# A three-mixer decoder with a routed mixture of experts: the two experts per token found by VectorE's list of eight, one more weight buffer, and a reordered layer

## What was changed

The two experts of a token are found in other instructions. Before, a maximum was compared with all values, and of equal ones the first was found by a minimum over indices, three times over. After, `match_replace` replaces the first occurrence of each wanted value by a marker, and `max` gives the eight largest values of a row, of which two are used. The separate one-hot rows of the first and second expert are made later, behind the exponentials of the gates. Besides:

- A new tile `spare` gives slot 3 of odd pairs a place of its own; in the second layer `streams` now serves slot 4.
- Loads for experts are issued earlier: one behind the ninth weight unit, four behind the last use of the mixer's outputs, the others behind the output projection. The order of waits within a pair's turn is changed.
- In the cross-attention, memory values are copied behind the first group of exponentials, and one copy moves from VectorE to ScalarE. The last turned quarter of the tokens is drained in two halves, by ScalarE and VectorE.
- The final norm's roots are taken for both halves of the tokens at once, and its second half is scaled on ScalarE, after a multiplication by the gain on VectorE.
- Some semaphores are merged, and the scratch space for dynamic DMA is set to 1024 bytes.

```diff
+FOUND, UNMET = 2e38, 3e38
...
+LEADS = [4] * 3 + [3] * 3 + [2] * 3 + [1] * 3
...
+        spare = sb("spare", [P, 4096])
...
-            return dense[:, s, :] if s < 3 else eslot(s)
+            return dense[:, s, :] if s < 3 else spare[:, :] if s == 3 else eslot(s)
 
         def last_odd_slot(s):
 
-            return streams[:, :, :].rearrange("p s c -> p (s c)") if s == 3 else odd_slot(s)
+            return streams[:, :, :].rearrange("p s c -> p (s c)") if s == 4 else odd_slot(s)
 
         def odd_of(l):
             return last_odd_slot if l == DEPTH - 1 else odd_slot
 
         def odd_apart(l, s):
-            return s < 3 or l == DEPTH - 1 and s == 3
+            return s < 4 or l == DEPTH - 1 and s == 4
...
-                for u in range(3, 12):
+                for u in range(3, 9):
                     load_unit(u)
+                load_of(3, 3, True)
+                for u in range(9, 12):
+                    load_unit(u)
+                wait_drained(sp, l, "av")
+                bank_full(sp, l, "o7")
+                alone(sp)
+                for s in (1, 3, 4, 5):
+                    load_of(s % 2, s)
                 bank_full(sp, l, "wo3")
                 alone(sp)
-                for s in range(1, 6):
-                    load_of(s % 2, s)
+                load_of(0, 2)
+                load_of(2, 0, True)
+                load_of(3, 1, True)
                 bank_full(sp, l, "memv")
                 alone(sp)
                 load_of(0, 0)
-
-                load_of(2, 0, True)
-                load_of(3, 1, True)
                 bank_full(sp, l, LAST_USE[11])
                 alone(sp)
                 load_of(2, 2, True)
-                ahead = int(odd_apart(l, 3))
+                ahead = int(odd_apart(l, 4))
                 if ahead:
                     sp.wait_ge(ev("memG_ring"), l)
                     bank_full(sp, l, "rt")
                     alone(sp)
-                    load_of(3, 3, True)
+                    load_of(2, 4, True)
...
-                    load_expert((t + ahead) % PAIRS, 3, odd != (ahead == 1))
+                    load_expert((t + 1) % PAIRS, 3, not odd)
+
+                def large_down(t, odd, it):
+
+                    sp.wait_ge(efilled[5], it * 2 - 1)
+                    alone(sp)
+                    load_expert((t + ahead) % PAIRS, 4, odd != (ahead == 1))
 
                 def down(t, odd, it):
                     sp.wait_ge(efilled[4], it * 2 - 1)
                     alone(sp)
                     load_expert(t % PAIRS, 5, odd)
-                    sp.wait_ge(efilled[5], it * 2 - 1)
-                    alone(sp)
-                    load_expert(t % PAIRS, 4, odd)
+                    if not ahead:
+                        large_down(t, odd, it)
 
                 def turn(t, odd, it, lead):
 
                     if lead == 0:
-                        if not ahead:
-                            other_rows(t, odd, it)
                         down(t, odd, it)
                     small_rows(t, odd, it)
                     if lead == 1:
-                        if not ahead:
-                            other_rows(t, odd, it)
                         down(t, odd, it)
                     large_rows(t, odd, it)
-                    if lead >= 2 and not ahead:
-                        other_rows(t, odd, it)
                     if lead == 2:
                         down(t, odd, it)
                     large_other_rows(t, odd, it)
                     if lead == 3:
                         down(t, odd, it)
-                    if ahead:
-                        other_rows(t, odd, it)
+                    other_rows(t, odd, it)
                     if lead == 4:
                         down(t, odd, it)
+                    if ahead:
+                        large_down(t, odd, it)
 
                 for t in range(1, 1 + STEPS_AHEAD):
-                    turn(t, t % 2 == 1, t, LEADS[l][t - 1])
+                    turn(t, t % 2 == 1, t, LEADS[t - 1])
...
-                    for d in range(4):
-                        k = 4 * j + d
-                        ins = pe.transpose(bk[:, d * P:(d + 1) * P], h[:, 1, k * P:(k + 1) * P], ident)
-                    bank_done(ins, f"zT{2 + j}")
+                    for use, d0, d1 in (("zT2", 0, 4),) if j == 0 else (("zT3", 0, 2), ("zT4", 2, 4)):
+                        bk = bank_free(pe, l, use)
+                        for d in range(d0, d1):
+                            k = 4 * j + d
+                            ins = pe.transpose(bk[:, (d - d0) * P:(d - d0 + 1) * P], h[:, 1, k * P:(k + 1) * P], ident)
+                        bank_done(ins, use)
...
+                exps(NN)
                 bk = bank_full(act, l, "memv")
                 for tt in range(2):
                     ins = copy(memv[:, tt, :], bk[:, tt * 256:(tt + 1) * 256], mem_rs[:, tt:tt + 1])
                 bank_drained(ins, "memv")
-                exps(NN)
                 keep_queries(1)
                 keep_pT(NN)
+                bank_drained(drain("xo0", [(coT[:, :, 0:P], lambda b: two(b[:, 0:256]), 1.0)]), "xo0")
...
-                turned("z", G_FFN, 1)
+                turned("z", G_FFN, 1, 2)
...
-                act.activation(xhat[:, tt, :], h[:, tt, :], ACT.Square,
+                act.activation(dense[:, tt, 0:D], h[:, tt, :], ACT.Square,
                                accum_out=ssq[:, tt:tt + 1]).then_inc(ev(f"squares{tt}_final"), 1)
+            act.wait_ge(ev("root_final"), 1)
+            act.activation(xhat[:, 1, :], xhat[:, 1, :], ACT.Identity,
+                           scale=rs[:, 1:2]).then_inc(ev("out1_ready"), 1)
...
+                link(V.memset(r_want, UNMET))
...
-                def first_of_max(best, vals, iota, n, onehot):
-
-                    link(V.tensor_tensor(onehot, vals, bc(best.unsqueeze(2), 2, n), EQ))
-                    link(V.tensor_tensor(onehot, onehot, bc(iota.unsqueeze(1), 2, n), MUL))
-                    link(V.tensor_reduce(r_min, onehot, AX, MIN))
-                    link(V.tensor_tensor(onehot, bc(iota.unsqueeze(1), 2, n), bc(r_min.unsqueeze(2), 2, n), EQ))
-
-                link(V.tensor_reduce(r_mg, lg, AX, MAX))
-                first_of_max(r_mg, lg, iota_g, 4, r_g1)
-
-                link(V.tensor_scalar(r_in.rearrange("p t (g e) -> p t g e", g=4), bc(r_g1.unsqueeze(3), 2, 4, 8),
-                                     1e30, -1e30, MUL, ADD))
+                def first_found(out_ap, wanted, values):
+                    for tt in range(2):
+                        ins = V.match_replace(out_ap[:, tt, :], wanted[:, tt, :], values[:, tt, :], FOUND)
+                    return ins
+
+                link(V.tensor_reduce(r_want[:, :, 0], lg, AX, MAX))
+                link(first_found(r_g8, r_want, rl[:, :, 0:8]))
+                link(V.tensor_scalar(r_in.rearrange("p t (g e) -> p t g e", g=4), bc(r_g8[:, :, 0:4].unsqueeze(3), 2, 4, 8),
+                                     FOUND, -1e30, NE, MUL))
+                V.tensor_tensor(rlog[:, :, 0:4], lg, bc(r_want[:, :, 0:1], 2, 4), SUB)
                 link(V.tensor_tensor(le, le, r_in, ADD))
-                link(V.tensor_reduce(r_e1, le, AX, MAX))
-                first_of_max(r_e1, le, iota_e, 32, r_o1)
-                link(V.scalar_tensor_tensor(r_in, r_o1, -1e30, le, MUL, ADD))
-                link(V.tensor_reduce(r_e2, r_in, AX, MAX))
-                first_of_max(r_e2, r_in, iota_e, 32, r_o2)
-                V.tensor_tensor(chosen_b[:, :, :], r_o1, r_o2, ADD).then_inc(ev("chosen"), 1)
-
-                V.tensor_tensor(rlog[:, :, 0:4], lg, bc(r_mg.unsqueeze(2), 2, 4), SUB)
-                V.tensor_tensor(rlog[:, :, 4], r_e2, r_e1, SUB).then_inc(ev("route_in"), 1)
+                for tt in range(2):
+                    ins = V.max(r_top8[:, tt, :], le[:, tt, :])
+                link(ins)
+                link(V.tensor_copy(r_want[:, :, 0:2], r_top8[:, :, 0:2]))
+                link(first_found(r_in, r_want, le))
+                V.tensor_scalar(chosen_b[:, :, :], r_in, FOUND, None, EQ).then_inc(ev("chosen"), 1)
+                V.tensor_tensor(rlog[:, :, 4], r_top8[:, :, 1], r_top8[:, :, 0], SUB).then_inc(ev("route_in"), 1)
...
+                link(V.memset(r_want[:, :, 1:2], UNMET))
+                link(first_found(r_o1, r_want, le))
+                link(V.tensor_scalar(r_o1, r_o1, FOUND, None, EQ))
+                link(V.tensor_tensor(r_o2, chosen_b[:, :, :], r_o1, SUB))
...
+            V.tensor_tensor(xhat[:, 1, :], h[:, 1, :], gain_row, MUL)
             for tt in range(2):
                 dve.wait_ge(ev(f"squares{tt}_final"), 1)
-                setup.link(inverse_root(setup.link, rs[:, tt:tt + 1], ssq[:, tt:tt + 1], 1.0 / D))
-                V.scalar_tensor_tensor(xhat[:, tt, :], h[:, tt, :], rs[:, tt:tt + 1], gain_row, MUL,
-                                       MUL).then_inc(ev("out_ready"), 1)
+            inverse_root(setup.link, rs, ssq, 1.0 / D).then_inc(ev("root_final"), 1)
```

(61 more changed lines are left out.)

## What the kernel has to compute

```python
def hier_moe(xn, w_rg, b_rg, w_re, b_re, w_gu, w_dn):
    ...
    lg = jnp.dot(xf, w_rg).astype(jnp.float32) + b_rg.astype(jnp.float32)
    p_grp = jax.nn.softmax(lg, axis=-1)
    grp = jnp.argmax(lg, axis=-1)
    ...
    le = jnp.take_along_axis(le, grp[:, None, None], axis=1)[:, 0]
    top_p, top_e = lax.top_k(jax.nn.softmax(le, axis=-1), EXPERT_TOP_K)
    gate = p_grp_sel * top_p / jnp.sum(top_p, axis=-1, keepdims=True)
    ...
    gu = lax.ragged_dot(xs, w_gu, sizes)
    g_, u_ = jnp.split(gu, 2, axis=-1)
    ys = lax.ragged_dot(jax.nn.silu(g_) * u_, w_dn, sizes)
```

## Baseline

| what | value |
|---|---|
| median of three runs | 1358.72 us (1358.48 to 1359.0) |
| the profiled execution's own time | 1357.6 us |
| its span in the profile | 1355.6 us |
| TensorE busy | 1214.8 us (90%) |
| VectorE busy | 482.4 us (36%) |
| ScalarE busy | 244.9 us (18%) |
| bytes moved | 455.28 MB, mean 336 GB/s |
| mean granted TensorE clock | 0.971 |

### Its profile

How to read it: one execution, slowest core, us unless ns; L and a number is a source line. 1 busy time by engine, 2 the same in 40 slices (tenths; PEclk the granted TensorE clock), 3 DMA queues, 4 the chain that set the end, 5 groups by cost and what they waited for, 6 DMA issues and landing times.

```text
span 1355.6 us, 26062 instructions
## 1 busy us (share of the span) xinstructions
PE 1214.8 (90%) x10680; PEld 720.0 (53%) x10680; DVE 482.4 (36%) x1096; ACT 244.9 (18%) x569; POOL 77.5 (6%) x104
## 2 busy tenths in 40 slices
PE   7999997998898898899899999979999899898995
PEld 6878664444444344344488885644444444343442
DVE  4276436322322232222243663352322232222323
ACT  3013223111111111111120222321111111111111
POOL 0221300100000000000031130000000000000000
PEclk9999997999999999999999999979999999899998
DMA  8331357999999999999944113889999999999993
GB/s 363 110 146 63 125 242 316 401 427 429 428 428 429 427 430 428 428 429 427 417 168 158 35 63 125 356 348 430 426 428 430 427 429 428 428 429 427 429 429 147
DMA packets 33268, 455.28 MB, mean 336 GB/s; under 512 B 3776, under 2 KB 4160, under 8 KB 5312
## 3 DMA queue, kind: packets, MB, share of 16 engines
q1 hardware_dynamic: 33216, 454.59, 80.0%
HBM read 453.53 MB, written 1.05 MB: 335 GB/s over the span
## 4 chain that ended last, share of the span: by engine, by line
PE 63%; DMA 28%; DVE 4%; issue 2%; ACT 2%; SPq 1%; DVEq 0%; ACTq 0%
PE bank L517 61%; DMA share<-in_w_dn 27%; DVE rest L1890 1%; PE bank L747 1%; PE bank L576 1%; ACT rest L1296 1%; SPq L393 1%; DMA share<-in_mem 1%; PE bank L1053 0%; DVE h L1510 0%; ACT streams L1209 0%; ACT rest L1209 0%; PE bank L525 0%; DVE share L1584 0%; PE bank L1045 0%
## 5 line engine op out<-in xcount | busy, mean ns | idle before, releaser
L517 PE MATMUL bank<-share,rest 128*32 128x512 f32 (+1 forms) x2432 | 274.7, 533 | 52.2 <-DMA share<-in_w_dn 38.2
L517 PE MATMUL bank<-dense,rest 128*32 128x256 f32 (+2 forms) x1824 | 187.2, 474 | 8.9 <-DMA share<-in_w_gu 5.9
L517 PEld LDWEIGHTS bank<-share,rest 128*32 128x32 f32 x2432 | 99.7, 114 | 152.5 <-issue 119.4
L517 PE MATMUL bank<-ring,rest 128*32 128x256 f32 (+1 forms) x1792 | 175.5, 479 | 2.8 <-DVE rest L1841 1.8
L517 PE MATMUL bank<-streams,dense 128*128 128x256 f32 (+2 forms) x992 | 166.2, 341 | 1.8 <-ACT streams L1140 1.8
L517 PEld LDWEIGHTS bank<-streams,dense 128*128 128x128 f32 (+1 forms) x992 | 144.3, 177 | 19.1 <-issue 3.5
L517 PE MATMUL bank<-rest 96*128 96x512 f32 (+1 forms) x288 | 122.0, 579 | 34.2 <-DVE rest L1890 34.2
L517 PEld LDWEIGHTS bank<-rest,xhat 128*128 128x128 f32 x1056 | 126.1, 196 | 42.7 <-issue 42.7
L517 PE MATMUL bank<-rest,xhat 128*128 128x96 f32 x1056 | 137.0, 284 | 2.6 <-DVE rest L1799 2.6
L517 PEld LDWEIGHTS bank<-dense,rest 128*32 128x32 f32 (+1 forms) x1824 | 68.2, 111 | 115.9 <-issue 85.6
L517 PEld LDWEIGHTS bank<-ring,rest 128*32 128x32 f32 x1792 | 62.8, 111 | 105.0 <-issue 82.1
(11 more groups left out here) (241 smaller groups left out, 970.8 us busy)
## 6 DMA issues: line engine op xcount, KB each, us to landing
share<-in_w_dn SPq DMA_DIRECT2D x64, 2048.0 KB, 18.6
ring<-in_w_gu SPq DMA_DIRECT2D x48, 2048.0 KB, 20.6
dense<-in_w_gu SPq DMA_DIRECT2D x48, 2048.0 KB, 23.8
share<-in_w_gu SPq DMA_DIRECT2D x24, 2048.0 KB, 21.5
dense<-in_w_units SPq DMA_DIRECT2D x18, 2048.0 KB, 9.4
streams<-in_w_gu SPq DMA_DIRECT2D x8, 2048.0 KB, 27.0
dense<-in_w_units SPq DMA_DIRECT2D x4, 1024.0 KB, 6.0
dense<-in_w_units SPq DMA_DIRECT2D x2, 1184.0 KB, 5.6
```

Of the source, the lines that this page charges most:

```text
L517: return pe.matmul(out_ap, lhsT=lhsT, rhs=rhs, start=start, stop=stop, skip_group_check=True)
```

## Timing with the edit

The kernel now needs 1.2% less time.

| | before | after |
|---|---|---|
| median | 1358.86 us (4 runs) | 1342.35 us (4 runs, 1341.19 to 1342.84) |
| ratio, 95% interval | | 0.9877, 0.986 to 0.9894 |
| span of the profiled execution | 1355.6 us | 1340.8 us |
| bytes moved | 455.28 MB | 455.28 MB, mean 340 GB/s |
| the experts' down-projection weights in the chain of waits | 27% | 22% |

A forecast was written before the change was run, and what follows sets the result against it. Weight transfers filling the DMA engines at 427 GB/s were taken to bound the expert loops. Savings of 8.6 us per layer, 17.2 us in two, plus about 1.8 us at the end: 1358.7 - 19.0, about 1340 us, range 1331 to 1350.

The forecast's parts named there:

- the reorderings: Ahead of the router in each layer: moving the memory-value copy (0.84 us) and other reorderings saves 1.5 us together.
- the final norm: At the kernel's end: two output scalings, 2.97 us apart, done on two engines, save about 1.8 us.
- one transfer less is owed when the loop starts: In each layer's expert loop: a further buffer holds one more transfer beforehand, saving 4.9 us per layer.
- The choice of experts: VectorE's 4.5 us from group maximum to chosen experts: about half as many steps, 2.2 us off per layer.
- The way to the other side: In-order load queue: down-projection transfers 1.5 us late in each of 32 pairs, 48 us added, near 1388 us; slower 0.07.

## Review

### Why the prediction was right

The forecast was 1340 us, and 1342.35 us were measured: direction and mechanism were right, and two small terms of the sum, for the reorderings and for the final norm, were taken too large.

**The main cause: one transfer less is owed when the loop starts.** The loop's end was taken as the time of the first free buffer plus the transfers still missing, 4.9 us each, so that a further buffer is worth 4.9 us in each of two layers, 9.8 us. With that buffer and its early loads put into the old kernel alone, the time fell by 10.2 us to 1348.27 us, though the first refill came as late as before; with the buffer taken out of the new kernel and the early loads kept, it rose by 9.2 us to 1351.51 us. In the loop the DMA engines run full at 427 to 428 GB/s before and after, so a transfer that is in place beforehand shortens the loop by its whole length. The traces show it without the noise of the medians: from the first refill (the first load that waits for a freed buffer) to the first layer's last weights it took 431.7 us before and 426.8 us after, 426.8 us with the buffer alone put into the old kernel, and 432.0 us with it taken out of the new one. (The buffer came with a new order of waits in both runs, which was not tried alone.)

**Filling idle DMA time is not the cause by itself.** The old kernel left the DMA engines at a share of 0.19 during the output projection, and the new one raises that to 0.69, which looks like the gain. But with early loads and no further buffer (1351.51 us) there was no gain to be seen from them: the engines merely stood idle later, at 0.35 just ahead of the loop, and the first buffer came free when it does in the new kernel, 52.7 against 52.3 us after the residual addition in the first layer. With the buffer and late loads the kernel took 1345.8 us, 3.4 us more than with early ones. TensorE then waited 3.2 us ahead of each layer's first pair for that pair's own weights, which the full queue had not brought yet, and the first buffer came free 54.8 and 55.2 us after the residual addition, about as late as before (55.2 and 55.3 us) instead of 52.3 and 52.0 us. So with the further buffer the early loads are what lets the shorter way to the router count; the forecast did not have this tie.

**The choice of experts: 2.2 us per layer, forecast and measured.** The forecast said that the time from the group maximum to the chosen experts falls by 2.2 us and that all of it reaches the end, because the first buffer comes free as much earlier. It went from 4.5 to 2.3 us, and with the old choice put back into the new kernel the time rose by 4.0 us to 1346.39 us. The part that the change is named after thus carries about a quarter of the 16.5 us. That nothing of it is lost on the way is not shown to the tenth: 32 matmuls of TensorE between the chosen experts and the first refill took from 4.9 us (granted clock 0.73) to 6.1 us (0.59) over the layers of the six traces, which moves the refill by about 1 us.

**The reorderings ahead of the router: 1.5 us per layer forecast, 1.1 us found.** From the residual addition after the output projection to the group maximum it took 38.5 us before and 37.4 us after, in both layers. The copying of memory values (0.84 us) could be read from a row, the rest was a guess ("perhaps as much again"), and 0.4 us of the term were not there. These moves were not run by themselves; the trace alone gives the number, and it gives it at the router. Two of the runs differ in little but these moves and the final norm: the old kernel with the buffer and its early loads (1348.27 us), and the new one with the old choice (1346.39 us). There the first refill came 0.2 us earlier in one layer and at the same distance in the other, so that what is won at the router doesn't always reach the loop.

**The final norm: 1.8 us forecast, 0.1 us found.** This is the step that failed. The forecast took the two scalings, 2.97 us apart, to be done at once and 1.8 us to be saved by it; the last scaling did end 1.4 us earlier against the last addition. It did not look at the two stores behind it: before, the first was on its way 3 us ahead of the second, and each took 2.6 us; now both are issued within 0.82 us and share the DMA engines, the slower one takes 3.5 us, and the end comes 4.5 us after the scaling instead of 3.15 us. That was read from the two traces and not tried by an experiment.

Added up: 19.0 us forecast, less 1.7 us at the end and 0.8 us for the reorderings, is 16.5 us. That the medians differ by just as much is luck in the last tenths. The two traces give 7.8 us per layer instead of the 8.2 us that these parts make, so 15.7 us with the end, and their spans differ by 14.8 us, since the traced new run was 0.9 us late from the start; the new kernel's four runs alone lie 1.65 us apart. The way to the other side, a load queue that holds transfers back by 1.5 us in each pair, did not come about: in the first layer's loop TensorE's waits for down-projection weights fell from 20.7 to 17.4 us, and those for the slot that got the new buffer from 6.6 to 1.1 us.

### What to carry to other kernels

- Where a loop is paced by transfers that never pause, its end is the first refill plus the transfers still owed. Count how many transfers are held when the first place comes free. A further place paid its full transfer here, in a loop where the compute engine had 20.7 us of waits for down-projection weights to give; a shorter preamble pays what it moves the first refill, and for that the weights of the first pair have to be there in time.
- Idle DMA time ahead of such a loop was worth nothing here once all places were full. Room comes first, early issue second. Once the time ahead of the loop is full, look at where the first consumer's own data stand in the queue; moving them to its front was not tried here.
- When two results that were staggered are made ready together, look at the stores behind them: staggering had hidden one of them here.

### What the runs showed that was not expected

The 64 matmuls that follow the layer's last landing took 5.37 us in one layer and 7.06 us in the other, and the change swapped the layers: before, 5.37 us in the first and 7.06 us in the second; after, the other way round. The granted clock was 1.00 in the short stretches and 0.76 in the long ones, a mean between the two levels of 1.2 and 2.4 GHz. Of the waits just ahead, 1.63 us stood before a long one and before a short one alike, so that the last wait by itself does not decide it; what does, these rows don't show. With the buffer alone in the old kernel the layers came out as in the new one; with the late loads, and with the old choice of experts, both were short, so that these two runs got back 1.7 us, again without a cause that these rows show. The 1.7 us cancel between the layers here, but in one layer taken alone they would have hidden a fifth of the gain of 7.8 us.
